# Five weight chunks of a decoder layer's feed-forward stage, each loaded by two DMAs of unequal row counts

## The chip, the cores and the metric

The program runs on all 8 cores of one Trainium2 chip (trn2). Each core executes the same instructions on its share of the tokens and streams all weights by itself. The metric is the device time of one execution in microseconds, that of the slowest core. Each core has TensorE (PE, matmuls), VectorE (DVE), ScalarE (ACT), GpSimd (POOL) and SyncE (SP), which issues DMAs, and 16 DMA engines.

## What is computed

One step of a hybrid decoder layer for 256 prompt tokens and 8 sequences of 8 new tokens, in float32. The part that matters here, from the reference (`...` where lines are left out):

```python
def finish_layer(x, o_a, o_b, ga, gb, w_branch_a, w_branch_b, w_out, ln1_g, ln1_b,
                 w_ff1, b_ff1, w_ff2, b_ff2, ln2_g, ln2_b):
    ...
    mix = jnp.einsum('bsd,de->bse', ga * br_a + gb * br_b, w_out)
    h = layer_norm(ALPHA * x + mix, ln1_g, ln1_b)
    u = jnp.square(jax.nn.relu(jnp.einsum('bsd,df->bsf', h, w_ff1) + b_ff1))
    f = jnp.einsum('bsf,fd->bsd', u, w_ff2) + b_ff2
    return layer_norm(ALPHA * h + f, ln2_g, ln2_b)
```

Ahead of it stand the projections, a banded and a gathered window attention with sinks, three dilated attentions, and a gated merge. The model width is 2048 and the feed-forward width 8192.

## The kernel before

Each core owns 40 token rows (32 prompt tokens and 8 new ones) and multiplies them by every weight. All weights lie in device memory as 234 chunks (`NC`) of 128 rows by 2048 columns of float32, 1 MiB each, in the order in which they are used. `GROUPS` sets that order: projections, branches, the output product, and from chunk 106 on the feed-forward stage (`FEED`), where groups of four chunks of the first product (`F1`) and of the second (`F2`) alternate.

The chunks go through a ring of `RAW` = 10 slots in on-chip memory (`raw`). SP runs one loop over them (L271 to L285). For chunk c it waits until PE has finished chunk c - 10 (`chunk_done`), and issues one DMA of 128 rows of 8 KB into slot c % 10; the DMA adds 16 to the slot's semaphore `loaded[c % RAW]` when all of it has landed. The last chunk alone is loaded in two halves by columns (L283). After the loop SP issues four DMAs that store the output, 40 rows of 512 columns each (L288).

PE walks through the chunks in the same order. For each it calls `product` (L897), which waits for the slot's semaphore and then makes the chunk's 8 matmuls against two sets of token columns (L916). The last matmul adds one to `chunk_done`. ACT and DVE copy results out, square, and add, one chunk or more behind. POOL issues the DMAs of constants and caches, the last of them before the feed-forward stage, but for two single rows.

So the order of the loads is fixed by hand, one queue carries all of them, and PE waits at each chunk for the semaphore of its slot:

```python
if c >= RAW:
    sp.wait_ge(chunk_done, c - RAW + 1)
...
sp.dma_start(raw[:, c % RAW], a["w"][c]).then_inc(loaded[c % RAW], 16)
```

Of the kernel before, what the change touches and what calls it, by code (L numbers as in the profile page):

```python
# [24 lines left out]
P = 128  # L25
# [41 lines left out]


NFIRST = FIRST[("KA", 0)]
ITEMS = [("XO", 0)] + [("W", c) for c in range(NFIRST)] + [("XX", 0), ("W", NFIRST), ("XX", 1)] + [("W", c) for c in range(NFIRST + 1, NC)]  # L70
RAW = 10
WIDE = [c for c, (group, _) in enumerate(CHUNKS) if group in (("KA", 0), ("K", 0), ("V", 0))]
# [55 lines left out]
def program(nc, a, o):  # L128
    ctx = ExitStack()
    with ctx:  # L130
        def sb(name, shape, dt=F32):
            return ctx.enter_context(nc.sbuf_tensor("s_" + name, shape, dt))

        def sem(name):
            return ctx.enter_context(nc.semaphore(name))

        def overlay(*sets):

            made = []
            for tensors in sets:  # L140
                with ExitStack() as own:
                    made.append([own.enter_context(nc.sbuf_tensor("s_" + n, s, d)) for n, s, d in tensors])
            size = max(sum(int(np.prod(s[1:])) for _, s, _ in t) for t in sets)
            ctx.enter_context(nc.sbuf_tensor("s_hold_" + sets[0][0][0], [P, size], F32))
            return made


        raw = sb("raw", [P, RAW, 2048])
# [19 lines left out]
            [("mT", [P, KD, NO], F32), ("xn", [P, D], F32), ("r", [P, D], F32), ("ue", [P, 2, W], F32)],  # L168
        )
        (qTp, qTs, kTa, kTb, kn, kca, QaS, Qblk, vstack, vA, vB, vaA, vaB, vns, vca), (hres, _) = overlay(  # L170
            [("qTp", [P, 20, NP_], F32), ("qTs", [P, 20, DT], F32), ("kTa", [P, 2, SEQ], F32), ("kTb", [P, 4, NB_KEYS], F32),
             ("kn", [P, 4, 96], F32), ("kca", [P, P + DT], F32), ("QaS", [P, P], F32), ("Qblk", [P, NG, 4, 64], F32),
             ("vstack", [P, W], F32), ("vA", [P, W], F32), ("vB", [P, W], F32), ("vaA", [P, P], F32), ("vaB", [P, P], F32),
             ("vns", [P, W], F32), ("vca", [P, P], F32)],
            [("hres", [P, KD, NO], F32), ("hres_pad", [P, 8], F32)],
        )
        (knat, vnat), (s1, s2), (g2, _) = overlay(
            [("knat", [P, KVW], F32), ("vnat", [P, KVW], F32)],
            [("s1", [P, W], F32), ("s2", [P, W], F32)],
# [13 lines left out]


        loaded = [sem(f"loaded{k}") for k in range(RAW)]
        half_loaded = [sem(f"half_loaded{k}") for k in range(2)]
        x_hi, x_lo, hi_done, lo_done, hi_used = (sem(n) for n in ("x_hi", "x_lo", "hi_done", "lo_done", "hi_used"))
        own_in, own_ready, chunk_done = sem("own_in"), sem("own_ready"), sem("chunk_done")
# [45 lines left out]
        def half_of(half):  # L244
            return slice(1024 * half, 1024 * half + 1024)
# [13 lines left out]
        def stage(half):  # L259
            return raw[:, RAW - 2 + half, 0:16 * NX].rearrange("p (k n) -> p k n", k=8)  # L260
# [7 lines left out]
        @block.sync  # L268
        def _(sp):
            for kind, c in ITEMS:  # L270
                if kind == "XO":  # L271
                    sp.dma_start(xs[:], a["x_own"].rearrange("p (k n) -> p k n", k=KD)).then_inc(own_in, 16)
                    continue
                if kind == "XX":
                    sp.dma_start(stage(c), a["x_oth"][c].rearrange("p (k n) -> p k n", k=8)).then_inc(others_in[c], 16)
                    continue
                if RAW - 2 <= c < RAW:
                    sp.wait_ge(x_lo, c - RAW + 3)
                if c >= RAW:
                    sp.wait_ge(chunk_done, c - RAW + 1)  # L280
                if c == NC - 1:
                    for half in range(2):
                        sp.dma_start(raw[:, c % RAW, half_of(half)], a["w"][c][:, half_of(half)]).then_inc(half_loaded[half], 16)  # L283
                    continue
                sp.dma_start(raw[:, c % RAW], a["w"][c]).then_inc(loaded[c % RAW], 16)  # L285
            for n in range(4):
                sp.wait_ge(y_done, n + 1)
                sp.dma_start(o["y"][:, W * n:W * n + W], xn[0:NO, W * n:W * n + W]).then_inc(y_stored, 16)  # L288
            sp.wait_ge(y_stored, 64)
# [78 lines left out]
        def _(act):  # L368
# [212 lines left out]
            for c in range(NC):  # L581
                if c == NFIRST:
                    for half in range(2):
# [55 lines left out]
        def _(dve):  # L639
# [190 lines left out]
            def split_low(j):  # L830
                c = WIDE[j]
                dve.wait_ge(hi_done, j + 1)
                if j >= 1:
                    dve.wait_ge(chunk_done, WIDE[j - 1] + 1)
                dve.tensor_tensor(wlo[:], raw[:, c % RAW], whi[:].bitcast(F32), ALU.subtract).then_inc(lo_done, 1)  # L835
# [3 lines left out]
            for c in range(NC):  # L839
                if c == NFIRST:  # L840
                    for half in range(2):
                        others_low(half)
                if c in WIDE:
                    split_low(WIDE.index(c))
                if c == NFIRST + 1:
                    dve.wait_ge(const_in, 16 * NCONST)
# [51 lines left out]
        def _(pe):  # L898
            def product(c, cols, tiles, out, tokens, first, last):

                w = raw[:, c % RAW].rearrange("p (t n) -> p t n", n=cols)
                parts = 2 if c == NC - 1 else 1
                for part in range(parts):
                    some = range(tiles * part // parts, tiles * (part + 1) // parts)
                    if parts == 2:
                        pe.wait_ge(half_loaded[part], 16)
                    else:
                        pe.wait_ge(loaded[c % RAW], 16 * (c // RAW + 1))  # L910
                    for t in some:
                        x = tokens(t)
                        if t % 2:
                            x = x[:, 0:NO]
                        low = LO * (t % 2)
                        mm = pe.matmul(out[low:low + x.shape[-1], 0:cols], x, w[:, t], start=first and t < 2, stop=last and t >= tiles - 2)  # L916
                return mm
# [32 lines left out]
            def projection(group, c, k):  # L950
                kind, n = group
                i = ORDER[group]
                cols, tiles = (256, 8) if kind == "KA" else (W, 4)
                own = acc_bank(group)
                if k == 0:
                    if c == 0:
                        pe.wait_ge(own_ready, 1)
                        pe.wait_ge(padded, 1)
                    if i >= 2:
                        pe.wait_ge(folded, i - 1)  # L960
                    if group in OTHERS:
                        done = [g for g in OTHERS if ORDER[g] < i]
                        if any(g in COPIED for g in done):
                            pe.wait_ge(others_copied, sum(g in COPIED for g in done))
                        rotated = [JOB[g, ROPED[g]] for g in done if g in ROPED and (i - ORDER[g]) % 2 == 0]
                        if rotated:
                            pe.wait_ge(roped, max(rotated) + 1)
                if kind == "KA":
                    pe.wait_ge(x_lo, k + 1)
                kt = tiles * k  # L970
                first, last = k == 0, k == NCHUNK_OF[kind] - 1
                if group in PAIRED:
                    mm = paired(c, kt, bank[own], bank[own + 1], first, last)
                else:
                    mm = product(c, cols, tiles, bank[own], lambda t: actT[:, kt + t], first, last)
                if c in WIDE:
                    mm = wide(c, kt, cols, tiles, (bank[own + 1], bank[own + 2]), first, last)
                mm.then_inc(chunk_done, 1)
# [135 lines left out]
            def branch(group, c, k):  # L1114
                kind, n = group
                if c == FIRST[BRANCH[0]]:
                    pe.wait_ge(o_out, NU)
                if kind == "BA" and k == 0 and n < 2:
                    pe.wait_ge(folded, len(PROJ) - 1 + n)
                if k == 0 and n >= 2:  # L1120
                    pe.wait_ge(br_sum, n - 1)
                kt = 4 * k + (8 if kind == "BB" else 0)
                product(c, W, 4, bank[acc_bank(group)], lambda t: oT[:, kt + t], k == 0, k == NCHUNK_OF[kind] - 1).then_inc(chunk_done, 1)
# [254 lines left out]
```

## Time and profile before

| what | value |
|---|---|
| median of 3 runs | 821.28 us (819.23 to 823.08) |
| the profiled execution's own time | 806.5 us |
| its span on the slowest core (core 4) | 804.6 us |
| spans of the other cores | 796.8 to 802.7 us |
| busy: PE | 607.9 us (76%) |
| busy: DVE, ACT, POOL | 117.6, 100.6 and 29.6 us |
| moved by the DMA engines | 261.05 MB, mean 324 GB/s |
| of that on the queue of SP | 247.87 MB |

The profile shows one execution. A share of busy time is a mean over stages with different limits, so what bounds a stage is read from that stage, and what a transfer costs from the work that ended last. The DMA share in a view by windows is the mean over the core's 16 DMA engines of the time in which they have a packet under way: 1.00 is all 16, and 1/16 is 0.06.

### The profile page before, as it was taken

How to read it: one execution, taken by the hardware profiler on the slowest of the kernel's cores; microseconds unless marked ns; L12 is line 12 of the kernel's file. 1: busy time of each engine (PE TensorE's matmuls, PEld its weight loads, DVE VectorE, ACT ScalarE, POOL GpSimd, SP SyncE). 2: the span in 40 equal slices, each digit the busy share in tenths (PEclk: the TensorE clock that was granted, in tenths of full speed). 3: DMA queues.
4: the chain of work that ended last, by engine and by line, in shares of the span. 5: the costliest groups of instructions: out<-in, count | busy, mean ns of one | idle time of the engine just before them, and what ended most of it. 6: DMA issues, size and time to landing. Idle time of an engine off the chain costs nothing.

```text
span 804.6 us, 6816 instructions; the slowest of 8 cores (796.8 to 804.6 us)
## 1 busy us (share of the span) xinstructions
PE 607.9 (76%) x2868; PEld 226.1 (28%) x2868; DVE 117.6 (15%) x214; ACT 100.6 (13%) x183; POOL 29.6 (4%) x80
## 2 busy tenths in 40 slices
PE   3598996999949998679796866666666666567664
PEld 0355431643314442232232321112211212122221
DVE  0352511322114201211210000000000000000004
ACT  1322111211322232102200000000000000000000
POOL 5000000001120020000000000000000000000000
PEclk9899999999969999999989999999999999999998
DMA  9999999999999999999999999999999999999991
GB/s 278 341 344 225 339 328 334 349 331 341 326 307 335 321 306 328 331 343 343 338 340 334 343 345 337 339 342 340 342 340 336 342 340 340 336 343 340 341 323 44
DMA packets 36950, 261.05 MB, mean 324 GB/s; under 512 B 4536, under 2 KB 4592, under 8 KB 6776
## 3 DMA queue, kind: packets, MB, share of 16 engines
q1 hardware_dynamic: 34472, 247.87, 91.8%
q0 software_dynamic: 2448, 12.74, 5.2%
q8 instruction: 23, 0.38, 0.2%
q14 instruction: 7, 0.06, 0.0%
HBM read 255.08 MB, written 7.73 MB: 327 GB/s over the span
## 4 chain that ended last, share of the span: by engine, by line
DMA 60%; PE 35%; issue 2%; DVE 1%; ACT 1%; SPq 0%; ACTq 0%
DMA s_raw<-in_w_dram 56%; PE psum L916 18%; DMA s_raw<-in_x_oth_dram 3%; PE psum L928 3%; PE psum L941 3%; PE psum L942 2%; PE psum L947 2%; PE psum L1043 1%; PE psum L1103 1%; PE psum L927 1%; PE psum L1162 1%; PE psum L1004 1%; PE psum L991 1%; ACT s_whi L577 0%; PE psum L1070 0%
## 5 line engine op out<-in xcount | busy, mean ns | idle before, releaser
L916 PE MATMUL psum<-s_raw,s_actT 128*40 128x512 f32 (+2 forms) x1088 | 263.7, 611 | 93.9 <-DMA s_raw<-in_w_dram 85.9
L916 PE MATMUL psum<-s_raw,s_uT 128*40 128x512 f32 (+1 forms) x512 | 123.4, 599 | 56.1 <-DMA s_raw<-in_w_dram 55.3
L916 PEld LDWEIGHTS psum<-s_raw,s_actT 128*40 128x40 f32 (+1 forms) x1088 | 73.4, 130 | 255.0 <-issue 143.3
L916 PEld LDWEIGHTS psum<-s_raw,s_uT 128*40 128x40 f32 (+1 forms) x512 | 30.3, 126 | 134.8 <-issue 134.4
L818 DVE TENSOR_TENSOR s_scratch<-psum,s_vecs 128x160 f32<-128x160 f32 x16 | 5.2, 325 | 362.0 <-PE psum L1214 362.0
L556 ACT ACTIVATE s_ue<-psum 104x512 f32<-104x512 f32 x16 | 9.6, 597 | 363.7 <-PE psum L916 363.7
L916 PE MATMUL psum<-s_raw,s_mT 128*40 128x512 f32 x128 | 30.7, 598 | 6.3 <-DMA s_raw<-in_w_dram 5.3
L941 PE MATMUL psum<-s_whi,s_xol 128*112 128x512 f32 (+1 forms) x96 | 33.7, 365 | 2.2 <-ACT s_whi L577 2.2
L942 PE MATMUL psum<-s_whi,s_xoh 128*112 128x512 f32 (+1 forms) x96 | 32.8, 355 | 0.0
L835 DVE TENSOR_TENSOR s_wlo<-s_raw,s_whi 128x2048 fp32r<-128x2048 f32 x10 | 22.9, 2291 | 50.5 <-ACT s_whi L577 50.5
L916 PE MATMUL psum<-s_raw,s_oT 128*40 128x512 f32 x96 | 22.8, 597 | 9.8 <-DMA s_raw<-in_w_dram 9.7
L927 PE MATMUL psum<-s_raw,s_xp 128*64 128x512 f32 x64 | 28.7, 596 | 1.8 <-DVE s_vnat L661 1.8
L928 PE MATMUL psum<-s_raw,s_actT 128*40 128x512 f32 x64 | 28.6, 595 | 0.0
L577 ACT ACTIVATE s_whi<-s_raw 128x2048 fp32r<-128x2048 f32 x10 | 19.1, 1911 | 55.6 <-PE psum L942 42.8
L941 PEld LDWEIGHTS psum<-s_whi,s_xol 128*112 128x112 f32 x96 | 16.7, 174 | 13.1 <-issue 6.1
L947 PE MATMUL psum<-s_wlo,s_xoh 128*112 128x512 f32 (+1 forms) x96 | 20.3, 357 | 0.0
L1214 PEld LDWEIGHTS psum<-s_sel,s_ue 104*128 104x128 f32 x128 | 15.5, 191 | 12.6 <-issue 12.6
L942 PEld LDWEIGHTS psum<-s_whi,s_xoh 128*112 128x112 f32 x96 | 16.7, 174 | 3.2
L1214 PE MATMUL psum<-s_sel,s_ue 104*128 104x40 f32 x128 | 17.4, 285 | 0.0
L947 PEld LDWEIGHTS psum<-s_wlo,s_xoh 128*112 128x112 f32 x96 | 15.1, 175 | 3.7
L380 ACT ACTIVATE s_tmp_lo<-psum 40x512 f32<-40x512 f32 (+1 forms) x16 | 9.2, 578 | 43.1 <-PE psum L916 19.9
L916 PEld LDWEIGHTS psum<-s_raw,s_mT 128*40 128x40 f32 x128 | 7.3, 116 | 26.0 <-issue 18.1
(218 smaller groups left out, 340.5 us busy)
## 6 DMA issues: line engine op xcount, KB each, us to landing
s_raw<-in_w_dram SPq DMA_DIRECT2D x233, 1024.0 KB, 28.9
s_kvc<-in_kT_b_dram POOLq DMA_DIRECT2D x1, 2304.0 KB, 16.1
s_kvc<-in_v_b_dram POOLq DMA_DIRECT2D x1, 2304.0 KB, 14.8
out_keep_b_dram<-in_cache_b_dram POOLq DMA_DIRECT2D x1, 2048.0 KB, 19.3
s_raw<-in_x_oth_dram SPq DMA_DIRECT2D x2, 896.0 KB, 23.7
out_keep_b_dram<-s_kvc POOLq DMA_DIRECT2D x7, 256.0 KB, 19.4
out_keep_b_dram<-s_mask_sb POOLq DMA_DIRECT2D x4, 256.0 KB, 8.5
s_raw<-in_w_dram SPq DMA_DIRECT2D x2, 512.0 KB, 25.8
```

Of the source, the lines that this page charges most:

```text
L380: act.activation(tmp_lo[0:NO, i % 2, 0:width], src[LO:M, 0:width], ACT.Copy).then_inc(lo_copied, 1)
L556: act.activation(ue[0:M, f % 2], bank[acc_bank(("F1", f))][0:M], ACT.Copy).then_inc(u_out, 1)
L577: act.activation(whi[:], raw[:, c % RAW], ACT.Copy).then_inc(hi_done, 1)
L835: dve.tensor_tensor(wlo[:], raw[:, c % RAW], whi[:].bitcast(F32), ALU.subtract).then_inc(lo_done, 1)
L916: mm = pe.matmul(out[low:low + x.shape[-1], 0:cols], x, w[:, t], start=first and t < 2, stop=last and t >= tiles - 2)
L927: pe.matmul(other[0:LO], xp[:, kt + t], w[:, t], **flags)
L928: mm = pe.matmul(out[LO:M], actT[:, kt + t, 0:NO], w[:, t], **flags)
L941: pe.matmul(out, xol[:, kt + t, some], hi[:, t], start=first and t == 0, stop=False)
L942: mm = pe.matmul(out, xoh[:, kt + t, some], hi[:, t], start=False, stop=False)
L947: mm = pe.matmul(out, xoh[:, kt + t, some], lo[:, t], start=False, stop=last and t == tiles - 1)
L991: mm = pe.transpose(bank[6 + j % 2][:, rows * t:rows * t + rows], src[:, P * t:P * t + P], ident[0:rows, 0:rows])
L1214: mm = pe.matmul(bank[2 + f % 2][:, NO * t:NO * t + NO], ue[0:M, f % 2, P * t:P * t + P], sel[0:M], start=True, stop=True)
```

## The change

Five chunks, 120, 135, 150, 180 and 210, all of the feed-forward stage, get a table `REST` with a row count each. SP loads such a chunk by two DMAs in place of one: the first n rows on the slot's semaphore as before, and rows n to 127 on a new semaphore, `rest_loaded`. Both follow the one wait for the slot. PE waits for both before the chunk's matmuls. The bytes, the slots, the order of the chunks and all else stay.

```diff
+REST = {120: 117, 135: 119, 150: 120, 180: 120, 210: 120}
...
+        rest_loaded = sem("rest_loaded")
...
+                    continue
+                if c in REST:
+                    n = REST[c]
+                    sp.dma_start(raw[0:n, c % RAW], a["w"][c, 0:n]).then_inc(loaded[c % RAW], 16)
+                    sp.dma_start(raw[n:P, c % RAW], a["w"][c, n:P]).then_inc(rest_loaded, 16)
                     continue
                 sp.dma_start(raw[:, c % RAW], a["w"][c]).then_inc(loaded[c % RAW], 16)
...
                         pe.wait_ge(loaded[c % RAW], 16 * (c // RAW + 1))
+                    if c in REST:
+                        pe.wait_ge(rest_loaded, 16 * (sorted(REST).index(c) + 1))
```

On SP, in the feed-forward stage, the program before has one row for all chunks there (a row is line, operation, destination<-source, rows x columns, and how often in a row):

```order
L285 DMA s_raw<-in_w_dram 128x2048 x228
L283 DMA s_raw<-in_w_dram 128x1024 x2
L288 DMA out_y_dram<-s_xn 40x512 x4
```

With the change the same place reads:

```order
L292 DMA s_raw<-in_w_dram 128x2048 x115
L289 DMA s_raw<-in_w_dram 117x2048
L290 DMA s_raw<-in_w_dram 11x2048
L292 DMA s_raw<-in_w_dram 128x2048 x14
L289 DMA s_raw<-in_w_dram 119x2048
L290 DMA s_raw<-in_w_dram 9x2048
L292 DMA s_raw<-in_w_dram 128x2048 x14
L289 DMA s_raw<-in_w_dram 120x2048
L290 DMA s_raw<-in_w_dram 8x2048
```

Nothing changes its place; five loads have become ten, and the pair of 120 and 8 rows comes twice more behind what is shown.

## Rows read from the trace of the kernel before

**Rows 1.** The chain that ended last, by engine and by line (the page).
```profile
DMA 60%; PE 35%; issue 2%; DVE 1%; ACT 1%; SPq 0%; ACTq 0%
DMA s_raw<-in_w_dram 56%; PE psum L916 18%; DMA s_raw<-in_x_oth_dram 3%; PE psum L928 3%; PE psum L941 3%; PE psum L942 2%; PE psum L947 2%; PE psum L1043 1%; PE psum L1103 1%; PE psum L927 1%; PE psum L1162 1%; PE psum L1004 1%; PE psum L991 1%; ACT s_whi L577 0%; PE psum L1070 0%
```

**Rows 2.** Windows of core 4, feed-forward stage: engines' busy us, clock, DMA share, GB/s.
```profile
core 4: us, PE busy (x) PEld busy (x) DVE busy (x) ACT busy (x) POOL busy (x), PEclk, DMA share, GB/s
...
480.00:560.00 80.00, 52.74 (x232) 15.05 (x228) 2.13 (x7) 1.79 (x3) 0.00 (x0) 1.00 1.00 340
...
720.00:776.00 56.00, 37.49 (x168) 11.42 (x168) 1.30 (x4) 1.79 (x3) 0.00 (x0) 1.00 1.00 341
```

**Rows 3.** Waits of core 4 on PE: us in total, times, longest.
```profile
PE psum L916 <- DMA s_raw<-in_w_dram: 156.2, 136, 8.4
```

**Rows 4.** Waits of SP's DMA queue, core 4.
```profile
SPq L285 <- PE psum L916: 545.6, 201, 17.2
```

**Rows 5.** DMA issues of the page: times, KB each, median us to landing.
```profile
s_raw<-in_w_dram SPq DMA_DIRECT2D x233, 1024.0 KB, 28.9
```

**Rows 6.** Windows of core 4 at the end of the stream, columns as before.
```profile
780.00:782.00 2.00, 1.07 (x6) 0.17 (x3) 0.00 (x0) 0.60 (x1) 0.00 (x0) 1.00 0.97 295
782.00:784.00 2.00, 2.00 (x9) 0.67 (x10) 0.00 (x0) 0.04 (x1) 0.00 (x0) 1.00 0.65 264
784.00:786.00 2.00, 2.00 (x9) 0.47 (x9) 0.69 (x1) 0.55 (x1) 0.00 (x0) 1.00 0.40 164
786.00:788.00 2.00, 2.00 (x10) 0.73 (x8) 0.51 (x1) 0.00 (x0) 0.00 (x0) 1.00 0.23 96
788.00:790.00 2.00, 1.54 (x8) 0.41 (x6) 0.18 (x1) 0.60 (x1) 0.00 (x0) 1.00 0.10 43
790.00:792.00 2.00, 2.00 (x12) 0.68 (x9) 0.00 (x0) 0.00 (x0) 0.00 (x0) 1.00 0.05 20
```

**Rows 7.** The same windows of core 2.
```profile
780.00:782.00 2.00, 1.07 (x8) 0.21 (x6) 0.00 (x0) 0.60 (x1) 0.00 (x0) 1.00 0.93 365
782.00:784.00 2.00, 2.00 (x10) 0.58 (x10) 0.00 (x0) 0.00 (x0) 0.00 (x0) 1.00 0.46 186
784.00:786.00 2.00, 2.00 (x10) 0.56 (x6) 0.69 (x1) 0.00 (x0) 0.00 (x0) 1.00 0.00 0
```

**Rows 8.** Span and mean granted TensorE clock of cores 2 and 4.
```profile
core 2: 796.8 us, clock 0.966
...
core 4: 804.6 us, clock 0.977
```

**Rows 9.** DMA view of core 4 from 480 to 560 us: packets by size.
```profile
DMA packets 3728, 27.17 MB, mean 340 GB/s; under 512 B 413, under 2 KB 413, under 8 KB 413
```

**Rows 10.** DMA view of core 4 from 792 us to the end: only the output's four DMAs.
```profile
DMA packets 200, 0.33 MB, mean 26 GB/s; under 512 B 40, under 2 KB 40, under 8 KB 200
...
out_y_dram<-s_xn SPq DMA_DIRECT2D x4, 80.0 KB
```

**Rows 11.** The loads' line by source, core 4: ns of one issue, minimum, median, maximum.
```profile
L285 SPq DMA_DIRECT2D s_raw<-in_w_dram x233: 327/328/707, 1.2 to 762.5; - x117
```

## The prediction

> **What bounds the kernel now.** I read the chain of waits first, for what the end of the run waited on: 60% of the chain is DMA and 35% TensorE (PE), and 56% is the single link from a weight chunk in device memory to its slot [rows 1]. Then the busy time by stretches, in the feed-forward stage, where all five changed chunks lie. From 480 to 560 us and from 720 to 776 us the DMA engines are busy all the time (share 1.00) and move 340 and 341 GB/s, while PE works 52.74 of 80 us [rows 2]. So a chunk of 1,048.6 KB takes 3.08 us to come, PE needs about 2, and PE stops at each chunk. The table of waits says the same: PE waited 156.2 us in 136 pieces for chunks, never over 8.4 us [rows 3]. SyncE (SP), which issues the loads, waits for PE to free slots, 545.6 us in all [rows 4]. That wait costs nothing as long as the DMA engines have work, and they have: a load lands 28.9 us (median) after its issue [rows 5], some nine chunks of queue.
>
> Third, the end of the stream, which is what this change is about. A chunk counts as loaded when the last of its 16 shares is there, and the 16 DMA engines do not run in step. In the windows at the end of core 4, the slowest, the DMA share is 0.97 from 780 to 782 us, and then 0.65, 0.40, 0.23, 0.10 and 0.05 [rows 6]. Times 16, that is 15.5, 10.4, 6.4, 3.7, 1.6 and 0.8 engines still at work. For almost 10 us fewer and fewer engines finish what the early ones finished long ago, and the last runs alone until some 791.6 us. On core 2 the share is 0.93, 0.46 and 0.00 in the first three windows [rows 7]: its engines stop nearly together, and it is the shortest core, 796.8 us against 804.6 [rows 8]. These windows tell how many engines are behind and by how much, but not which.
>
> **The change part by part.** Where a DMA has 128 rows each engine takes 8. The window of 80 us shows it in counts: 27.17 MB is 25.9 chunks, with 413 packets under 512 bytes, 16 a chunk [rows 9]: one closing packet per engine. The four output DMAs of 40 rows show 40 such packets [rows 10], so 10 each: 10 engines with 4 rows, not 14 with 3. I read from this that a DMA takes as many engines as divide its rows. Then 117 rows go to 13 engines (9 each), 119 to 7 (17 each) and 120 to 15 (8 each); the rests of 11, 9 and 8 rows go to 11, 9 and 8 engines, a row each. The Trainium skill ("DMA: Bandwidth & Descriptors", section "Why a DMA increments its semaphore by 16 and not by 1") states this, the largest divisor up to 16, and adds that the lowest-numbered engines are used; the counts agree with the first part, and no run here shows the second.
>
> I take it, as an assumption, that all ten DMAs count engines from the same end. Summed over the five chunks and against 8 rows a chunk, engines 0 to 6 get 15 rows more (+2, +10, and +1 three times); 7 gets 2 fewer, 8 gets 5, 9 and 10 get 6, 11 and 12 get 7, 13 and 14 get 16, and 15 gets 40 fewer. It adds to zero: nothing is saved, work is moved between engines. With all 16 at work, 340 GB/s is 21.3 GB/s each, or 0.385 us for a row of 8 KB. With few at work it is faster: 43 GB/s on 1.6 engines is 26.9 GB/s, 0.305 us a row [rows 6]. So engines 0 to 6 end 4.6 to 5.8 us later, 13 and 14 end 4.9 to 6.2 us earlier, and 15 ends 12.2 to 15.4 us earlier. Since no engine runs dry before the end (nine chunks of queue), it does not matter where on the way a row is moved: it counts at the end.
>
> What can be won: after 782 us core 4 still moves 264, 164, 96, 43 and 20 GB/s in windows of 2 us [rows 6], 1,174 KB. At 340 GB/s that is 3.5 us, so evenly spread work would end at 785.5 us in place of 791.6: **6.1 us at most**. The new spread is not even. At its end seven engines have some 20 rows more than engines 7 to 12 (15, and 5.5 fewer on average). For 20 rows, 6.1 us, seven engines move 7 x 26.9 = 188 GB/s and not 340, which loses 6.1 x (1 - 188/340) = 2.7 us. So core 4 gains 3.4 to 6.1 us if the engines that are relieved are the late ones. Core 2, which has nothing to gain, loses up to the same 2.7 us and ends at 799.5, which caps the gain of the slowest core at 5.1. I take **4.5 us**, within both.
>
> Beside it, edits at nothing, with their cover. Five more DMA issues on SP take 0.33 us each, 0.71 at most [rows 11], 1.6 to 3.5 us, hidden by the 28.9 us of queue; if that ran out, they would count in full. Five more waits on PE are instructions in front of a wait that is there anyway, and what stands behind them, the chunk's 8 matmuls, needs all rows in either kernel. At chunk 135 seven engines must bring 10 rows more, so that chunk may land up to 10 x 0.385 = 3.9 us later and PE with its followers may stand for that long once; the stream goes on meanwhile, so it isn't lost at the end. After the last load nothing changes: 791.6 to 804.6 us is the last half chunk, the layer norm and the four outputs.
>
> **Sum.** The profiled execution took 806.5 us, 1.9 over its span; 806.5 - 4.5 = 802.0. The median of the runs is 821.28, 14.8 us above that execution. Nothing in the trace says where these 14.8 us lie; I carry the gain over unchanged: 821.28 - 4.5 = **816.8 us**.
>
> **The rivals.** *The late engines are not the relieved ones, nor the loaded ones* (end between the two, 819 to 821 us). If on the slowest core the last engine is one of 7 to 12, it is relieved of 2 to 7 rows, 0.6 to 2.1 us, and the seven loaded ones come up to the same end. For it: the shares fall in steps, so several engines are late, not one; against it: 13 to 15 are relieved by far more. If the pieces were spread like a whole DMA, the change would do nothing at all, 821.3; the 10 closing packets for 40 rows speak against that. The Trainium skill's rule for kernel authors on that page, that two transfers to disjoint partition halves share the same engines and only serialize, would give just this time; it speaks of halves, and the counts say that 117, 119 and 120 rows are not spread that way.
>
> *A late engine gets more work* (slower). If the engine that runs alone until 791.6 us is one of the seven loaded, its 15 rows, at 0.305 us, put the end 4.6 us later: 825.9 us. It decides from the first row on, as nobody is waiting behind it. By counting, 7 in 16 engines are such. Against it speaks only that early engines outnumber late ones: 10 of 16 have stopped, on the mean, by the window from 784 to 786 us [rows 6]. The Trainium skill ("DMA: Bandwidth & Descriptors", section "Latency and other measured facts") says that engines 7 and 15 are usually slower than the others; by that the slower case would not happen, 15 would end early and 7, with 2 rows fewer, would set the end. No view here tells engines apart, so it shifts little.
>
> **How the numbers follow.** 0.5% (4.1 us) is about what a measurement of this kernel can tell from no change. Forecast (late engines relieved, 3.4 to 5.1 us and more if the longer runs have later engines): 0.45. Ends meet in between: 0.33. A loaded engine was the late one: 0.22. The forecast puts most of its chance just over the 0.5%, and the first rival leaves none there, so faster is 0.45, within 0.5% is 0.33 and slower is 0.22. The range goes from 809 (engines that are late by twice as much in the runs of 821 us, 12 us won) to 825.5, just short of the full price of the slower case.
>
> **What would show it.** Right: the DMA share after 782 us falls from near 1 to 0 in some 5 us on core 4; packets under 512 bytes rise by 29 (24 + 16 + 3 x 23 in place of 5 x 16); cores draw together at 799 to 801 us. Wrong: a tail as long as before, one engine at its end (then another was late), or a tail at 0.4 (seven of 16) that lasts over 6 us, the loaded ones. A stream below 340 GB/s between 420 and 776 us would show that the short DMAs cost throughput, which I put at nothing.

## The result and the profile after

| kernel | runs | median, us | range, us |
|---|---|---|---|
| before | 6 | 821.64 | 819.23 to 833.26 |
| changed | 6 | 846.44 | 841.99 to 851.5 |

The ratio is **1.0438 [1.0328, 1.0548]**: slower. It leaves out the executions in a slower state, into which some fall whatever the kernel; the medians of all runs, above, stand at 1.030. The prediction was 816.8 us in a range up to 825.5, with a chance of 0.22 for slower: wrong in sign and in size. Repeated in two later series (below), the change came to 1.0216 both times, some 17.7 us of 820.

The page of the changed kernel (its slowest core, core 3; profiled execution 847.47 us, span 845.7), the rows of clock and DMA in 40 slices of 21 us, the count of packets, and the chain by line:

```profile
PEclk9799999988868888999898996989999899999998
DMA  9999999999989699999999999999999999999980
GB/s 270 340 350 217 339 332 339 342 305 340 310 245 310 213 305 327 332 338 339 344 338 284 332 303 296 335 274 329 346 343 290 324 339 348 342 272 341 347 300 31
DMA packets 36979, 261.05 MB, mean 309 GB/s; under 512 B 4565, under 2 KB 4621, under 8 KB 6805
...
DMA 56%; PE 38%; issue 2%; DVE 1%; ACT 1%; SPq 1%; ACTq 0%
DMA s_raw<-in_w_dram 53%; PE psum L925 21%; PE psum L937 3%; DMA s_raw<-in_x_oth_dram 3%; PE psum L950 3%; PE psum L951 2%; PE psum L956 2%; PE psum L1052 1%; PE psum L1112 1%; PE psum L936 1%; PE psum L1013 1%; PE psum L1171 1%; PE psum L1000 1%; PE psum L1079 0%; PE psum L1094 0%
```

The chain is as before, DMA 56% against 60% [rows 1]. From the 21st slice on, where the changed chunks lie, the bytes dip in single slices (284, 303 and 296, 274, 290, 272) while the DMA row stays at 9: the engines are busy and move less. Packets under 512 bytes are 4565, 29 more than the 4536 on the page of before.

The slices before that (245 and 213 GB/s, with DMA digits of 8 and 6 and clock digits of 6 and 8) are another matter. Windows of two cores of this execution, columns as in [rows 2]; first core 3:

```profile
core 3: us, PE busy (x) PEld busy (x) DVE busy (x) ACT busy (x) POOL busy (x), PEclk, DMA share, GB/s
210.00:320.00 110.00, 100.61 (x490) 38.79 (x489) 17.28 (x48) 26.99 (x68) 13.84 (x46) 0.77 0.90 281
...
440.00:776.00 336.00, 220.27 (x920) 66.63 (x920) 8.45 (x26) 7.17 (x12) 0.00 (x0) 0.93 1.01 318
```

and core 6, ahead of the stage, in it, and in its last windows of 2 us:

```profile
core 6: us, PE busy (x) PEld busy (x) DVE busy (x) ACT busy (x) POOL busy (x), PEclk, DMA share, GB/s
210.00:320.00 110.00, 98.80 (x544) 38.19 (x540) 18.67 (x50) 31.12 (x74) 12.74 (x44) 0.92 0.98 323
440.00:776.00 336.00, 222.07 (x943) 67.61 (x939) 7.79 (x24) 7.76 (x13) 0.00 (x0) 0.93 1.00 325
...
798.00:800.00 2.00, 1.55 (x8) 0.27 (x4) 0.28 (x1) 0.00 (x0) 0.00 (x0) 1.00 0.72 274
800.00:802.00 2.00, 1.00 (x6) 0.44 (x8) 0.00 (x0) 0.00 (x0) 0.00 (x0) 1.00 0.63 264
802.00:804.00 2.00, 1.45 (x10) 0.29 (x8) 0.00 (x0) 0.60 (x1) 0.00 (x0) 1.00 0.45 186
804.00:806.00 2.00, 2.00 (x11) 0.55 (x9) 0.00 (x0) 0.58 (x1) 0.00 (x0) 1.00 0.17 70
806.00:808.00 2.00, 2.00 (x10) 0.94 (x10) 0.69 (x1) 0.02 (x1) 0.00 (x0) 1.00 0.13 55
808.00:810.00 2.00, 2.00 (x10) 0.83 (x8) 0.69 (x1) 0.00 (x0) 0.00 (x0) 1.00 0.11 39
810.00:812.00 2.00, 1.69 (x9) 0.47 (x8) 0.00 (x0) 0.60 (x1) 0.00 (x0) 1.00 0.06 27
812.00:814.00 2.00, 2.00 (x12) 0.69 (x9) 0.36 (x1) 0.00 (x0) 0.00 (x0) 1.00 0.03 10
```

Six of the eight cores of this execution, core 3 among them, had a granted TensorE clock of 0.77 between 210 and 320 us and got 281 GB/s or about that; cores 6 and 7 had 0.92 and 0.94 and got 323 and 327, as core 4 of before did (0.94, 324 GB/s). The first changed chunk is issued at 429 us, so those lost bytes, (324 - 281) x 110 us or 13.9 us of stream, are not its doing, and core 3's span is no measure of the change. Core 6 is the one to read. It loses (340 - 325) / 340 x 336 = 14.8 us in the stage against [rows 2]. Its tail then lasts some 16 us, not 10 [rows 6]: after 798 us it moves 925 GB/s x 2 us = 1.85 MB, 5.4 us at 340, so 10.6 us are lost there where 6.1 were. Together that is 14.8 + 4.5, some 19 us, by the DMA stream alone.

Where in the stage the bytes go is plain in the DMA view of core 3 from 480 to 560 us, 40 slices of 2 us:

```profile
DMA  9999999999999999999999999999999999999999
GB/s 348 324 356 356 332 336 340 344 352 332 303 193 193 229 172 184 205 344 389 385 352 299 311 332 336 336 336 332 348 324 336 307 340 340 332 225 225 233 221 242
DMA packets 3325, 24.25 MB, mean 303 GB/s; under 512 B 367, under 2 KB 367, under 8 KB 367
```

and in the windows around that first dip:

```profile
500.00:502.00 2.00, 0.84 (x4) 0.00 (x0) 0.00 (x0) 0.00 (x0) 0.00 (x0) 1.00 1.02 303
502.00:514.00 12.00, 5.35 (x16) 1.21 (x16) 0.00 (x0) 0.00 (x0) 0.00 (x0) 0.86 1.03 196
514.00:518.00 4.00, 0.00 (x0) 0.00 (x0) 0.00 (x0) 0.00 (x0) 0.00 (x0) 0.60 0.98 367
```

In the same 80 us before moved 27.17 MB [rows 9], now 24.25: 2.9 MB or 8.6 us less, in two dips (the second goes on to 566 us), and at about 340 GB/s as before between them. In the dips every engine has a packet under way all the time, and it takes longer: at 196 GB/s an engine does 12.3 GB/s, which is 0.67 us for a row of 8 KB, against 0.385 with all 16 at work in before. So the engines have not run out of work: the transfers themselves have become slow, in reading or in writing, which this view does not tell. TensorE's clock is not the reason. In windows of 1 us from 502 to 508 us core 3 still has a granted clock of 1.00, and its stream is already down to 164 to 238 GB/s; from 514 to 518 us the clock is 0.60, and the stream moves 367.

### The profile page after: what moved, and what is told of

It is laid out like the page before. It is cut to its first block, busy times and chain, and to the rows that moved or that the text cites. A ratio compares the mean times of both kernels' runs of the same rounds, so it can differ in the third digit from the quotient of the medians.

```text
span 845.7 us, 6823 instructions; the slowest of 8 cores (825.8 to 845.7 us)
## 1 busy us (share of the span) xinstructions
PE 646.0 (76%) x2868; PEld 237.9 (28%) x2868; DVE 117.6 (14%) x214; ACT 100.7 (12%) x183; POOL 29.6 (3%) x80
## 2 busy tenths in 40 slices
DMA packets 36979, 261.05 MB, mean 309 GB/s; under 512 B 4565, under 2 KB 4621, under 8 KB 6805
## 4 chain that ended last, share of the span: by engine, by line
DMA 56%; PE 38%; issue 2%; DVE 1%; ACT 1%; SPq 1%; ACTq 0%
DMA s_raw<-in_w_dram 53%; PE psum L925 21%; PE psum L937 3%; DMA s_raw<-in_x_oth_dram 3%; PE psum L950 3%; PE psum L951 2%; PE psum L956 2%; PE psum L1052 1%; PE psum L1112 1%; PE psum L936 1%; PE psum L1013 1%; PE psum L1171 1%; PE psum L1000 1%; PE psum L1079 0%; PE psum L1094 0%
## 5 line engine op out<-in xcount | busy, mean ns | idle before, releaser
L925 PE MATMUL psum<-s_raw,s_actT 128*40 128x512 f32 (+2 forms) x1088 | 287.4, 659 | 106.6 <-DMA s_raw<-in_w_dram 100.0
L925 PE MATMUL psum<-s_raw,s_uT 128*40 128x512 f32 (+1 forms) x512 | 127.3, 615 | 54.8 <-DMA s_raw<-in_w_dram 54.4
L925 PEld LDWEIGHTS psum<-s_raw,s_actT 128*40 128x40 f32 (+1 forms) x1088 | 78.6, 137 | 282.5 <-issue 161.0
L936 PE MATMUL psum<-s_raw,s_xp 128*64 128x512 f32 x64 | 34.0, 688 | 1.8 <-DVE s_vnat L668 1.8
L937 PE MATMUL psum<-s_raw,s_actT 128*40 128x512 f32 x64 | 33.9, 686 | 0.0
```

Source lines behind the costliest of these rows:

```text
L936: pe.matmul(other[0:LO], xp[:, kt + t], w[:, t], **flags)
L937: mm = pe.matmul(out[LO:M], actT[:, kt + t, 0:NO], w[:, t], **flags)
```

## The experiments

Each kernel was timed against the kernel before on the same chip. 1% is some 8.2 us. The expectation of *cols* names three explanations, Places, Count and Two, to which the later ones go back.

| label | which chunks, how cut | ratio to before |
|---|---|---|
| cols | 5, two DMAs of 128 half rows | 1.0017 [0.9987, 1.0047] |
| halves | 5, 64 + 64 rows | 1.0201 [1.0178, 1.0224] |
| r112 | 5, 112 + 16 | 1.0129 [1.0075, 1.0182] |
| r120 | 5, 120 + 8 | 1.0131 [1.0071, 1.019] |
| c16 | 5, eight of 16 neighbouring rows | 1.0181 [1.0086, 1.0276] |
| s16 | 5, eight of every eighth row | 1.0198 [1.0129, 1.0266] |
| x16 | 5, as c16 in the slot, as s16 at the source | 1.014 [1.0055, 1.0224] |
| change_again | the change | 1.0216 [1.0132, 1.03] |
| spread10 | 10, eight of 16 rows, far apart in turn | 1.0198 [1.0157, 1.0238] |
| clump10 | 10, the same DMAs in another order | 1.0404 [1.0359, 1.0449] |
| ten120 | 10, 120 + 8 | 1.0429 [1.0391, 1.0467] |
| src10 | 10, one DMA each, every second source row | 0.9974 [0.9957, 0.999] |
| n117 | 5, 117 + 11 | 1.017 [1.0066, 1.0273] |
| n119 | 5, 119 + 9 | 1.031 [1.0207, 1.0414] |
| n120b | 5, 120 + 8 | 1.0147 [1.0078, 1.0216] |
| change3 | the change | 1.0216 [1.0144, 1.0288] |

### What of the change costs: the second DMA, the engines, or the rows

*cols* keeps the second DMA, issue, semaphore and wait of every chunk, and cuts by columns, so that both DMAs have 128 rows:

```diff
-                    n = REST[c]
-                    sp.dma_start(raw[0:n, c % RAW], a["w"][c, 0:n]).then_inc(loaded[c % RAW], 16)
-                    sp.dma_start(raw[n:P, c % RAW], a["w"][c, n:P]).then_inc(rest_loaded, 16)
+                    sp.dma_start(raw[:, c % RAW, half_of(0)], a["w"][c][:, half_of(0)]).then_inc(loaded[c % RAW], 16)
+                    sp.dma_start(raw[:, c % RAW, half_of(1)], a["w"][c][:, half_of(1)]).then_inc(rest_loaded, 16)
```

> The same five chunks are loaded by two DMAs each, cut by columns: both have all 128 rows, of 4 KB. Three theories of the 25 us that the change costs. Places: a DMA of fewer than 128 rows sends several engines at once to the same part of on-chip memory, and its packets take about twice as long. Count: the cost comes from fewer engines with more rows each. Two: the second DMA, its issue and its wait cost the time, 5 us a chunk. Places and count expect no difference from the kernel before (within 0.5%, 4 us), two expects +25 us, some 846 us.

*halves*, *r112* and *r120* change only the table: 64, 112 or 120 for all five chunks. 64 and 112 rows (and 16) divide by 16, so that all engines have work; 120 takes 15.

```diff
-REST = {120: 117, 135: 119, 150: 120, 180: 120, 210: 120}
+REST = {120: 64, 135: 64, 150: 64, 180: 64, 210: 64}
```

> The five chunks are cut into 64 and 64 rows, so that all 16 engines work on each DMA with 4 rows each. Count expects no difference (16 engines, 4 rows, twice). Places expects nearly the full cost, +15 to +25 us, with the stream at some 200 GB/s in place of 340 while such a chunk is under way. Two expects +25 us.

> 112 and 16 rows: 16 engines with 7 rows each, and then 16 with one. Count expects no difference. Places expects +15 to +30 us, since neither DMA has the 128 rows. Two expects +25 us.

> All five chunks as 120 and 8 rows (15 engines with 8 rows each, then 8 with one), in place of 117, 119 and three times 120. Places expects about what the change costs, +20 to +25 us, as each chunk costs alike. Count expects +5 us or less, since an engine has 8 or 9 rows as before and the costly chunk, 7 engines with 17 rows, is gone.

Cut by columns, the change is free. Cut by rows, it costs 10 to 17 us, and most at 64 + 64, where all 16 engines share evenly. So the issue and the wait are not the cause, and it does not take fewer engines to have the cost; what the costly cuts share is that a DMA has fewer than 128 rows. The sizes were a miss in part: r112 and r120 cost some 11 us, less than Places gave them (15 to 30, and 20 to 25) and more than Count did. The DMA views of core 7, 420 to 740 us in 40 slices of 8 us, first cols, then halves:

```profile
GB/s 335 338 320 333 343 337 334 314 338 337 341 333 332 345 336 342 339 335 334 336 340 339 332 338 337 309 353 334 332 335 344 332 336 335 345 342 322 330 344 339
```

```profile
GB/s 348 337 335 256 302 377 336 325 348 269 287 413 311 321 343 271 255 413 311 338 339 343 336 342 339 339 348 254 272 400 323 326 348 340 340 341 347 343 338 248
```

Halves has a dip for each of its five chunks (256, 269, 271, 254, 248), after most of them a short rise to 400 and more that gives back part; cols has none.

### Where the two halves meet: in memory or in the slot

Next, the same chunks cut into eight DMAs of 16 rows, one row an engine: 16 neighbours, or every eighth row; *x16* crosses the two, neighbours in the slot and every eighth row at the source.

```diff
-                    n = REST[c]
...
+                    for i in range(8):
+                        done = rest_loaded if i else loaded[c % RAW]
+                        sp.dma_start(raw[16 * i:16 * i + 16, c % RAW], a["w"][c, 16 * i:16 * i + 16]).then_inc(done, 16)
...
-                        pe.wait_ge(rest_loaded, 16 * (sorted(REST).index(c) + 1))
+                        pe.wait_ge(rest_loaded, 16 * 7 * (sorted(REST).index(c) + 1))
```

*s16* has `raw[i:P:8, ...]` and `a["w"][c, i:P:8]`; *x16* the slot of the first and the source of the second, so that its rows stand in the wrong places of the slot and its output is not the layer's.

> The five chunks are loaded by eight DMAs of 16 rows each, rows and partitions 16i to 16i+15, one row for each of the 16 engines. Places: by the Trainium skill (SBUF - State Buffer, Door 1: The DMA port swizzle) 16 neighbouring partitions lie on 4 ports, so four engines share one at a time. An engine's packet of 8 KB takes 0.305 us alone; with four on one place 1.22 us, eight of them 9.8 us a chunk in place of 3.1, so +25 to +34 us, about twice what two 64-row halves cost (15.5 us). A theory that only the number of DMAs counts expects the same for this run and the next.

> The same eight DMAs of 16 rows, but with every eighth row and partition (i, i+8, ..., i+120). Places: the 16 partitions then lie on 8 ports, two engines on each, so the packets double to 0.61 us and it costs like the halves, +12 to +20 us, half of the run with neighbouring partitions. Number of DMAs: the same as that run. If what counts is how the rows lie in device memory, it differs from that run too, and the third run of this call decides.

> Eight DMAs of 16 rows, into 16 neighbouring partitions as in the first run, but read from every eighth row as in the second; the five chunks' rows so stand in the wrong partitions. If the places in on-chip memory count, it costs like the first (+25 to +34 us, the stream below 180 GB/s at such a chunk); if the reads from device memory count, it costs like the second.

> The change as it stands, on the chip of the other three runs. +20 to +28 us if the chip makes no difference; +10 to +15 us, as the run with 120 and 8 rows in all five chunks showed, if it was the chip of that run that made the cost smaller.

A miss: c16 was put at 25 us or more and cost some 15, s16 cost 16 as expected and x16 11.5, and the three can't be told apart. A likely reason, which no view shows, is that the expectation took the engines to run in lockstep. At the end of the stream before they are up to 10 us apart [rows 6], so the pieces that should have met may have been under way at different times. x16 was thus no test of source against slot. The repeat of the change gave 1.0216, some 18 us, between the two ranges that were given.

A better pair leaves the pieces as they are and changes only their order. Ten chunks, to double the effect; the rows at which the eight DMAs of a chunk begin:

```diff
+REST = {c: 16 for c in range(112, 222, 11)}
...
+                    for i, at in enumerate((0, 16, 64, 80, 32, 48, 96, 112)):
+                        done = rest_loaded if i else loaded[c % RAW]
+                        sp.dma_start(raw[at:at + 16, c % RAW], a["w"][c, at:at + 16]).then_inc(done, 16)
```

That is *spread10*; *clump10* has the order `(0, 32, 16, 48, 64, 96, 80, 112)`. *ten120* cuts those ten chunks in 120 + 8, and *src10* leaves them whole, but takes every second row of two chunks (`a["w"][c:c + 2]`), so that only the reading side changes (its output is not the layer's either).

> Ten chunks (112, 123, ..., 211), each by eight DMAs of 16 neighbouring rows, in an order in which one DMA and the next lie in different parts of on-chip memory (rows from 0, 16, 64, 80, 32, 48, 96, 112). Engines that are a row or two apart then write to different places. Places expects less than the next run, +10 to +25 us for the ten chunks. A theory in which only the number, the size or the reads of the DMAs count expects this run and the next to be equal, since both have the same eighty DMAs with the same rows and differ in their order alone: about twice the five-chunk run with neighbouring rows, +24 us.

> The same ten chunks and eighty DMAs as in the run before, in an order in which two DMAs in a row go to the same 4 ports (0, 32, 16, 48, 64, 96, 80, 112; the Trainium skill's page SBUF - State Buffer has partitions 32 apart on one port). Places expects clearly more than the run before: +35 to +60 us, and the stream below 180 GB/s in the chunk. The other theories expect the two to be equal.

> The same ten chunks by two DMAs each, of 120 and 8 rows. If each such chunk costs on its own, it is twice the run with five (1.3%, 10 us): +18 to +28 us. If the cost is of another kind (a drift of the engines, once set off), ten cost about what five cost, +10 us.

> The same ten chunks by one DMA of 128 rows each, as in the kernel before, but read from every second row of this chunk and the next, so the ten chunks hold other rows of the weights. Nothing else changes. If it is the writing into on-chip memory that slows the short DMAs, this costs nothing (within 0.5%). If the order of the reads from device memory does it, rows twice as far apart should cost something, +5 us or more.

The order alone doubles the cost: 1.0198 against 1.0404, intervals far apart, with the same eighty DMAs, sizes, issues and waits. What differs is which rows are moved close together in time: 0 to 15 with 16 to 31 in spread10, or with 32 to 47 in clump10. That is so in the slot, where they are written, and in device memory, where they are read, as each DMA has the same rows on both sides. clump10 cost 33 us, a little less than the 35 to 60 expected, and its stream on core 7 from 480 to 560 us falls to 188 GB/s in a slice of 2 us, not below 180. The DMA views of core 7, columns as above, first spread10, then clump10:

```profile
GB/s 353 332 311 226 389 314 347 273 313 361 332 315 271 377 306 348 265 306 365 325 324 269 367 310 351 268 313 367 332 315 290 366 312 335 279 327 356 327 308 288
```

```profile
GB/s 375 313 341 236 280 380 311 343 209 333 349 337 300 281 370 323 340 234 316 370 322 303 236 342 358 324 259 263 331 358 318 232 301 354 325 285 216 317 345 336
```

Both dip about once in every 36 us, as often as a changed chunk comes; after the first dip spread10 goes to 265 to 290 in a slice, clump10 mostly to 209 to 236. Whole chunks read in another order, src10, cost nothing (0.9974): reading rows that lie farther apart is not what costs. That speaks for the writing side, but it does not settle it, since no pair of kernels changed the order of the short DMAs' writing and kept that of their reading. ten120 costs 35 us for ten chunks, more than either of its two ranges: 3.5 us each, where r120's five came to 2.1 each.

### What the change's own row counts cost

*n117*, *n119* and *n120b* give all five chunks the same count, and *change3* is the change once more, all on one chip.

```diff
-REST = {120: 117, 135: 119, 150: 120, 180: 120, 210: 120}
+REST = {120: 119, 135: 119, 150: 119, 180: 119, 210: 119}
```

> All five chunks as 117 and 11 rows (13 engines with 9 rows). The writing into few places costs as with 120 rows, 10 us, and engines 0 to 10 get 10 rows more over the five chunks: +10 to +18 us.

> All five chunks as 119 and 9 rows (7 engines with 17 rows). If only the places count, +10 to +15 us like 120 rows. If the moved rows count too, seven engines get 50 rows more and end 15 to 19 us later than the others: +20 to +35 us.

> 120 and 8 rows in five chunks once more, on the chip of the other two: +10 us as before, up to +18 us, half of what ten such chunks cost on another chip (35 us).

> The change on this chip: if the five chunks' costs add up, one of 117, one of 119 and three of 120, it lies between the run with 120 and the run with 119, +12 to +22 us, nearer to the first.

117 costs 14 us, 120 12, and 119, the one that goes to seven engines with 17 rows each, 25. From these the change would cost (13.9 + 25.4 + 3 x 12.1) / 5 = 15 us; it was measured at 17.7, with intervals of 6 to 9 us either side: within these, the parts make the whole. All four lie in the ranges expected. In n119 the engines also run short of work at times; its core 4 (columns as in the windows above):

```profile
660.00:740.00 80.00, 50.85 (x212) 15.20 (x214) 1.95 (x6) 1.79 (x3) 0.00 (x0) 0.94 0.97 315
```

The share is 0.97 there, and not 1.00: beside the slower packets, some engines have nothing left, as one would expect where seven carry the 119 rows.

No kernel that computes the layer beat the one before. A cut that relieves late engines and still has 128 rows in each DMA was not tried.

## Why the prediction was wrong

**The stage is bound by the DMA stream: right.** It still is, share 1.00 at 325 GB/s on core 6, and the 14.8 us that the stream loses there are most of the loss.

**A DMA takes as many engines as divide its rows: borne out by the counts** (29 more closing packets, as forecast), and by n119, whose seven engines cost twice what thirteen or fifteen do.

**"It adds to zero: nothing is saved, work is moved between engines", at 0.305 to 0.385 us a row: this is the step that failed.** The price of a row was read where all 16 engines carry a whole chunk [rows 2], or where one or two are left [rows 6], and was carried over to DMAs of fewer rows. In the dip of chunk 135 a row takes about 0.67 us, on the mean of 16 engines, and the stage, put at no loss, loses 14.8 us on core 6. The sign that the prediction gave for this came: a stream below 340 GB/s between 420 and 776 us. It named the assumption in its last part, "the short DMAs cost throughput, which I put at nothing", and gave it no bound and no rival, though none of its rows shows such a load in the stage. The nearest are the output's, 40 rows on 10 engines, after the stream is over [rows 10]; their 26 GB/s is a mean with idle time in it. The same view has the rates in 40 slices of 0.315 us:

```profile
GB/s 0 0 0 0 0 0 0 0 0 0 0 0 0 0 0 0 0 0 0 0 0 0 215 46 0 0 98 137 26 0 0 215 46 0 0 98 137 26 0 0
```

Two of the four move their 82 KB in two slices, 0.63 us, which is 130 GB/s or more. At 130 a chunk takes 8 us and not 3. As a bound from the nearest row, an estimate, five such chunks would have put the upper end some 25 us up, near 846, and not at 825.5.

**The mechanism, as far as the runs carry it:** the explanation called Places says that with 128 rows the 16 engines write 16 different parts of on-chip memory, that with fewer several write the same part, and that they then slow each other. Shown: the cut by rows costs and that by columns doesn't (cols, halves); it does not take fewer engines (halves); reading whole chunks in another order costs nothing (src10); which short DMAs come next to each other decides by a factor of two (spread10, clump10). Not shown: that the short DMAs meet in writing and not in reading, since spread10 and clump10 differ in the order of both, and c16, s16 and x16, which cross the two, came out alike (1.0181, 1.0198 and 1.014, each give or take 0.7 to 1%).

The Trainium skill ("SBUF — State Buffer", section "Door 1: The DMA port swizzle (why `[64,N]` ≈ `[32,N]`)") states that on-chip memory has 16 DMA ports, that partitions 32 apart share one, and that a transfer to partitions 0 to 63 reaches only 8, some 218 GB/s at most. The first dip of halves below, 201 to 258 GB/s, lies around that; the 196 GB/s on core 3 belong to 119 and 9 rows, so they are no such test. The rule of the Trainium skill on the same page for a DMA-bound transfer (section "Summary: rules for kernel authors"), 128 partitions and one DMA, not several, points to a slower kernel; the runs agree with its first half, while cols, two DMAs of 128 partitions, cost nothing. That the conflict sits in these ports, and not elsewhere on the way to the slot, no view here shows.

**4.5 us won at the end: not seen.** The tail of core 6 is longer (16 us) than that of core 4 before (10 us). The shares fall step by step to one engine, and the views don't tell engines apart, so whether the relieved engines were the late ones stays open; after dips of this size the order in which engines come to the end may be another one anyway.

**Edits at nothing:** the five issues and waits, right (cols). The view of the second DMAs' line on core 3 (ns of an issue: minimum, median, maximum; below, who waited for it, us and times):

```profile
L290 SPq DMA_DIRECT2D s_raw<-in_w_dram x5: 445/476/3237, 429.8 to 732.7; - x5
...
  PE psum L925: 18.0, 5
```

PE waited 18.0 us for them in 5 waits, 3.6 us each, about the 3.9 us that were put at chunk 135 alone; it is the slow stream seen from PE, not a cost beside it. One miss stands in the same row: an issue was put at 0.71 us at most, and one of these took 3.24 us; the DMA share of the stage stays at 1.01 on that core, so the queue covered it.

**The rivals.** "The late engines are not the relieved ones" would have given 819 to 821, and so would the Trainium skill's rule beside it ("DMA: Bandwidth & Descriptors", section "Rules for kernel authors"), that two halves only serialize; halves at +16.5 us says that they do more than that. "A late engine gets more work" had the sign, but 4.6 us and another cause. The Trainium skill's row on engines 7 and 15 ("DMA: Bandwidth & Descriptors", section "Latency and other measured facts"), which the prediction set against that rival, puts their slowness by a best guess to the descriptor rings of DMAs that GpSimd issues; these loads are SP's, so it should have shifted nothing.

**Open:** the first series gave 1.0438 [1.0328, 1.0548], above both repeats ([1.0132, 1.03] and [1.0144, 1.0288]). In the stage the three agree: from 420 to 776 us the mean of the eight cores, in one execution each, is 324, 323 and 322 GB/s, against 341 before, which is 18 to 20 us of stream. So what the first series has above the repeats is not seen in the stage. Its profiled execution lost time at a lower clock ahead of the stage on six cores (from 210 to 320 us the mean of the eight is 292 GB/s, against 325 before); the repeats have 302 and 314 there, and whether that explains the timed runs too isn't shown. The medians of the changed kernel are near each other (846.4, 843.6 and 847.9 us), and it is rather the kernel before that differs between the series (821.6, 825.3 and 830.7 us).

Ten chunks of 120 + 8 cost over three times what five do (ten120, r120). In the same window the mean of the cores loses only twice as much: 318 GB/s in ten120 against 339 in src10 of its series, 22 us, and 325 in r120 against 335 in cols of its series, 11 us. The time is that of the slowest core, and the cores of ten120 lie far apart (308 to 331 GB/s); why they do isn't settled. And spread10's own 16 us may hold, besides conflicts, something for the seventy extra DMAs.

## What to carry to other kernels

Split a load by columns, not by partitions, when it is one of a stream that keeps all DMA engines busy: two DMAs of all 128 rows cost nothing here, and the cuts by rows cost 1.6 to 5 us a chunk of 1 MiB. Where a DMA share of 1.00 goes with fewer GB/s than elsewhere in the same trace, the engines aren't short of work, but their transfers take longer; look at bytes beside the share. And a price per row holds for the form of transfer that it was read from: where the trace has no row of the new form, its cost needs a bound on the side of loss.

## What the hardware showed unexpectedly

Eighty DMAs of 16 rows cost 2.0% or 4.0% by their order alone. A chunk in two DMAs of 64 rows, all 16 engines at work in each, drew the whole stream down to some 200 to 260 GB/s for about 10 us, then for some 8 us it ran at 410 to 430, where 340 is the steady rate:

```profile
GB/s 340 332 348 332 369 344 303 340 201 233 221 258 246 422 410 418 430 393 303 295 324 324 307 315 344 315 360 332 344 336 311 360 213 201 217 242 246 315 406 426
```

That is the DMA view of core 7 of halves, 480 to 560 us in slices of 2 us: two of its chunks, each a dip and a rise. Counted against 340 GB/s, the first dip costs 3.2 us, the rise gives back 2.2, and the slower slices behind it take 1 again. What is left, some 2 us, is the chunk's price on this core. The kernel lost 3.3 us a chunk, as its time is that of the slowest core, core 5 in this execution: from 420 to 740 us core 5 moves 321 GB/s, core 7 328.
